# Convolution and silu of x and B tiles in two halves of columns, with the next slab's split in front

### What is the reference?

```
h = RMSNorm(x)
q, k, v, g, z, xBC, dt = split(h @ w_in)            # w_in: 1024 x 6672
y = conv_b + sum(xpad[:, i:i + t] * conv_w[i] for i in range(4))
x, B, C = split(silu(y))
a = silu(g) * dilated_attention(qknorm(q), qknorm(k), v)
s = gated_rmsnorm(ssd(x, softplus(dt), B, C), z)
x_out = x_in + concat([a, s]) @ w_out
```

### What does the change do?

For x and B tiles the first tap, the three further taps and the silu each run over columns 0 to 1023 and then 1024 to 2051, with one semaphore step for each half; the transposes of columns 0 to 1023 wait for the first half only. The first silu half stands one unit after the tile's last unit, the second two units after it. C tiles stay whole. Where the unit that starts a convolution is also the last of its slab, the copy and the subtraction of the next split stand in front of the first tap and of the convolution; before, they stood at the head of the next iteration, behind them.

```diff
@@ -76,6 +76,7 @@
 GROUPS_X = GROUPS[:6]
 GO, GB4, GE2 = 5, 6, 7
 C_FIRST = FIRST_OWN - 1
+CONV_HALF = 8 * P
 Q_TINY = 32
 SLAB = 256
 NC = SEQ // P
@@ -194,6 +195,8 @@
     is_x, is_b, is_c = (lambda m: m < KT), (lambda m: KT <= m < KT + 2), (lambda m: m >= KT + 2)
     conv_at = {m: x_last[m] + (2 if is_c(m) else 0) for m in tile_no}
     tile_at = {v: m for m, v in conv_at.items()}
+    halves = lambda m: ((C_FIRST, CW),) if is_c(m) else ((0, CONV_HALF), (CONV_HALF, CW))
+    halves_to = lambda t: sum(len(halves(w)) for w in tile_no if tile_no[w] < t)
     before = lambda m, kind: sum(1 for w in tile_no if tile_no[w] < tile_no[m] and kind(w))
     TILES_TURNED = 4
     turned_before = lambda m: TILES_TURNED * (before(m, is_x) + before(m, is_b))
@@ -348,7 +351,6 @@
         ROW_W = ROWS_ALL // ROW_PARTS
         onehot = xc[0:BUCKETS + 1, 0:ROWS_ALL]
         rows = xc_in[0:H, 0:ROWS_ALL]
-        conv_from = lambda m: 0 if m < KT + 2 else C_FIRST
         weight_col = {"q": qk_col[:, 0:1], "k": qk_col[:, 1:2]}
 
         def bank_free(engine, u):
@@ -599,14 +601,14 @@
                 m = units[u]["m"]
                 t = tile_no[m]
                 if t >= 1:
-                    act.wait_ge(conv_sum, t)
+                    act.wait_ge(conv_sum, halves_to(t))
                     act.wait_ge(tail_taken, 2 * t)
                 else:
                     act.wait_ge(cleared, 3)
                 act.copy(xc_in[:, C_S:C_S + TAPS - 1], window[:, m, :]).then_inc(window_set, 1)
 
             def first_tap(m):
-                t, first = tile_no[m], conv_from(m)
+                t = tile_no[m]
                 act.wait_ge(x_taken, x_no[x_last[m]] + 1)
                 act.wait_ge(s_taken, t + 1)
                 act.wait_ge(window_set, t + 1)
@@ -615,12 +617,13 @@
                     act.wait_ge(t_turned, turned_before(m))
                 else:
                     act.wait_ge(dt_stored, 16)
-                act.activation(xc[:, first:CW], xc_in[:, first:CW], ACTF.Identity, bias=cb[:, m:m + 1], scale=cw[:, m, 0:1]).then_inc(conv_first, 1)
-
-            def silu_x(m):
-                t, first = tile_no[m], conv_from(m)
-                act.wait_ge(conv_sum, t + 1)
-                act.activation(xc[:, first:CW], xc[:, first:CW], ACTF.Silu).then_inc(conv_act, 1)
+                for first, end in halves(m):
+                    act.activation(xc[:, first:end], xc_in[:, first:end], ACTF.Identity, bias=cb[:, m:m + 1], scale=cw[:, m, 0:1]).then_inc(conv_first, 1)
+
+            def silu_x(m, half):
+                first, end = halves(m)[half]
+                act.wait_ge(conv_sum, halves_to(tile_no[m]) + half + 1)
+                act.activation(xc[:, first:end], xc[:, first:end], ACTF.Silu).then_inc(conv_act, 1)
 
             def square_q(u):
                 i = q_no[u]
@@ -677,14 +680,16 @@
                 act.activation(weight[:, :, :], weight[:, :, :], ACTF.Exp).then_inc(weight_exp, 1)
 
             for u in range(NU + 6):
-                if u - 1 in split_after:
-                    s = split_after[u - 1]
+                if u - 1 in split_after and u - 1 not in tile_at:
                     act.wait_ge(mm_done, u)
-                    high_w(s)
+                    high_w(split_after[u - 1])
                 if u in kv_no:
                     take_k(u)
                 if u in x_no and units[u]["g"] == GO:
                     set_window(u)
+                if u in split_after and u in tile_at:
+                    act.wait_ge(mm_done, u + 1)
+                    high_w(split_after[u])
                 if u in tile_at:
                     first_tap(tile_at[u])
                 if u - 1 in q_no:
@@ -692,8 +697,9 @@
                 if u - 1 in stage_no:
                     silu_stage(u - 1)
                 for m in tile_no:
-                    if conv_at[m] == u - (1 if is_c(m) else 2):
-                        silu_x(m)
+                    for half in range(len(halves(m))):
+                        if conv_at[m] == u - 1 - half:
+                            silu_x(m, half)
                 if u == SET_UP + 2:
                     steps_of_exp()
                 if u == SET_UP + 3:
@@ -770,7 +776,7 @@
 
             def keep(m):
                 t = tile_no[m]
-                pool.wait_ge(conv_act, t + 1)
+                pool.wait_ge(conv_act, halves_to(t + 1))
                 own = with_axes(xc[:, 0:1], [[P, OWN_C], [2, PER_C]], C_FIRST + 1)
                 if is_x(m):
                     if m >= 1:
@@ -908,7 +914,7 @@
                 spread_x(L)
             def turn_tile(m, i):
                 t = tile_no[m]
-                pe.wait_ge(conv_act, t + 1)
+                pe.wait_ge(conv_act, halves_to(t) + i // 2 + 1)
                 if i < 2:
                     pe.wait_ge(x_weighed, 3 * before(m, is_x))
                     pe.wait_ge(x_owned, 2 * before(m, is_x))
@@ -1052,7 +1058,7 @@
                 at = rstd_at(unit["g"])
                 dve.wait_ge(mm_done, u + 1)
                 if u == x_first[unit["m"]] and t >= 1:
-                    dve.wait_ge(conv_sum, t)
+                    dve.wait_ge(conv_sum, halves_to(t))
                     dve.wait_ge(tail_taken, 2 * t)
                 dve.tensor_tensor(with_axes(xc_in[:, 0:1], [[group["step"], own]], TAPS - 1 + group["first"]), banks[u % BANKS][:, 0:own],
                                   rstd[:, at:at + own], ALU.mult).then_inc(x_taken, 1)
@@ -1060,18 +1066,20 @@
                     dve.tensor_tensor(xc_in[:, TAPS - 1 + C_S:TAPS + C_S], banks[u % BANKS][:, OWN:OWN + 1], rstd[:, S0:S0 + 1], ALU.mult).then_inc(s_taken, 1)
 
             def convolve(m):
-                t, first = tile_no[m], conv_from(m)
+                t = tile_no[m]
                 dve.wait_ge(x_taken, x_no[x_last[m]] + 1)
                 dve.wait_ge(s_taken, t + 1)
                 dve.wait_ge(window_set, t + 1)
                 dve.tensor_copy(tail[:, m, 0, :], xc_in[:, SEQ:SEQ + TAPS - 1]).then_inc(tail_taken, 1)
                 dve.tensor_copy(tail[:, m, 1, :], xc_in[:, C_S + 1:C_S + TAPS]).then_inc(tail_taken, 1)
-                dve.wait_ge(conv_first, t + 1)
-                for i in range(1, TAPS):
-                    if i > 1:
-                        dve.wait_ge(conv_step, (TAPS - 2) * t + i - 1)
-                    dve.scalar_tensor_tensor(out=xc[:, first:CW], in0=xc_in[:, first + i:CW + i], scalar=cw[:, m, i:i + 1], in1=xc[:, first:CW],
-                                             op0=ALU.mult, op1=ALU.add).then_inc(conv_step if i < TAPS - 1 else conv_sum, 1)
+                for half, (first, end) in enumerate(halves(m)):
+                    done = halves_to(t) + half
+                    dve.wait_ge(conv_first, done + 1)
+                    for i in range(1, TAPS):
+                        if i > 1:
+                            dve.wait_ge(conv_step, (TAPS - 2) * done + i - 1)
+                        dve.scalar_tensor_tensor(out=xc[:, first:end], in0=xc_in[:, first + i:end + i], scalar=cw[:, m, i:i + 1], in1=xc[:, first:end],
+                                                 op0=ALU.mult, op1=ALU.add).then_inc(conv_step if i < TAPS - 1 else conv_sum, 1)
 
             def steps_a():
                 dve.wait_ge(dt_in, 16 * 5)
@@ -1356,6 +1364,8 @@
                 if u - 2 in tile_at and is_x(tile_at[u - 2]):
                     differences(tile_at[u - 2])
                 if u in tile_at:
+                    if u in split_after:
+                        low_w(split_after[u])
                     convolve(tile_at[u])
 
 
```

### What did one profiled run look like?

The page is one execution under the profiler, slowest core; times in us unless marked ns, Lnnn a source line. Parts: engine busy times, 40 slices in busy tenths (PEclk is TensorE's granted clock), DMA queues, the critical chain, the costliest instruction groups (busy, mean ns, idle before and its releaser), DMA issues. The chain is left out here.

```text
span 1153.3 us, 17740 instructions; the slowest of 8 cores (1125.1 to 1153.3 us)
## 1 busy us (share of the span) xinstructions
PE 968.8 (84%) x6971; PEld 925.1 (80%) x6971; DVE 542.3 (47%) x1169; ACT 360.7 (31%) x613; POOL 142.9 (12%) x210
## 2 busy tenths in 40 slices
PE   2578589899999999899999999999063999986497
PEld 0357589799999999799999999999063998974497
DVE  0886545656454654633333333332241565636543
ACT  1653512413232223323333333332120343421231
POOL 0111000000000000033333333332200000000100
PEclk9988799998888888889999999999565898975589
DMA  9300141310331020324355355231498698922034
GB/s 255 129 1 1 52 110 29 95 50 3 76 94 42 6 74 19 106 87 114 116 157 149 97 151 163 80 113 55 118 243 242 154 220 223 294 58 74 19 131 126
DMA packets 75715, 124.72 MB, mean 108 GB/s; under 512 B 13040, under 2 KB 61984, under 8 KB 72290
## 3 DMA queue, kind: packets, MB, share of 16 engines
q1 hardware_dynamic: 72426, 119.67, 37.1%
q10 hardware_dynamic: 3208, 3.93, 1.2%
HBM read 98.23 MB, written 34.29 MB: 115 GB/s over the span
## 5 line engine op out<-in xcount | busy, mean ns | idle before, releaser
L869 PE MATMUL bank<-p_K_hi,p_w_hi 128*128 128x258 f32 (+5 forms) x592 | 195.2, 330 | 25.0 <-issue 10.8
L869 PE MATMUL bank<-p_w_hi,p_K_hi 128*128 128x256 f32 (+1 forms) x704 | 203.5, 289 | 0.0
L869 PE MATMUL bank<-p_w_hi,p_K_lo 128*128 128x256 f32 (+1 forms) x704 | 199.4, 283 | 0.0
L869 PE MATMUL bank<-p_w_lo,p_K_hi 128*128 128x256 f32 (+1 forms) x704 | 199.4, 283 | 0.0
L869 PE MATMUL bank<-p_K_lo,p_w_hi 128*128 128x258 f32 (+5 forms) x592 | 190.9, 323 | 0.0
L869 PE MATMUL bank<-p_K_hi,p_w_lo 128*128 128x258 f32 (+5 forms) x592 | 190.7, 322 | 0.0
L869 PEld LDWEIGHTS bank<-p_K_hi,p_w_hi 128*128 128x128 f32 (+1 forms) x592 | 120.2, 203 | 29.8 <-issue 18.6
L869 PEld LDWEIGHTS bank<-p_w_lo,p_K_hi 128*128 128x128 f32 (+1 forms) x704 | 131.5, 187 | 0.0
L869 PEld LDWEIGHTS bank<-p_w_hi,p_K_lo 128*128 128x128 f32 (+1 forms) x704 | 131.4, 187 | 0.0
L869 PEld LDWEIGHTS bank<-p_w_hi,p_K_hi 128*128 128x128 f32 (+1 forms) x704 | 131.4, 187 | 0.1
L869 PEld LDWEIGHTS bank<-p_K_hi,p_w_lo 128*128 128x128 f32 (+1 forms) x592 | 120.2, 203 | 3.5 <-issue 1.9
(11 more groups left out here) (269 smaller groups left out, 1739.4 us busy)
## 6 DMA issues: line engine op xcount, KB each, us to landing
p_w_raw<-w_slabs SPq DMA_DIRECT2D x26, 1024.0 KB, 6.2
a_k_high<-kT SPq DMA_DIRECT2D x32, 336.0 KB, 6.9
a_table<-bias SPq DMA_DIRECT2D x16, 545.5 KB, 9.9
ahead_w_lo_raw<-w_outT SPq DMA_DIRECT2D x16, 512.0 KB, 4.5
kT<-p_k_hi SPq DMA_DIRECT2D x8, 673.0 KB, 10.0
kT<-p_k_lo SPq DMA_DIRECT2D x8, 673.0 KB, 10.7
a_k_low<-kT SPq DMA_DIRECT2D x16, 336.0 KB, 8.6
v_all<-p_v_sb SPq DMA_DIRECT2D x8, 640.0 KB
```

Of the source, the lines that this page charges most:

```text
L869: last = pe.matmul(out, left, right, start=k == 0 and i == 0, stop=k == KT - 1 and i == 2)
```

### What were the times without the change?

| what | value |
|---|---|
| time, median of 3 runs (lowest, highest) | 1154.1 us (1150.01, 1157.19) |
| time of the profiled execution | 1155.15 us |
| its span on the slowest core, core 3 | 1153.3 us |
| spans of the 8 cores | 1125.1 to 1153.3 us |
| TensorE matmul busy | 968.8 us (84%) |
| VectorE, ScalarE busy | 542.3 us (47%), 360.7 us (31%) |
| one tap of an x tile on ScalarE, silu of it | 2.10 us, 1.91 us |
| copy and subtraction of a split | 1.90 us, 2.28 us |
| granted TensorE clock on core 3: 160 to 180, 180 to 200, 280 to 460, 500 to 520 us | 0.83, 1.00, 0.81, 1.00 |

### Faster or slower?

The kernel now needs 1.3% less time.

The changed kernel took 1138.3 us as the median of four runs (1131.9 to 1144.5), against 1153.4 us (1150.0 to 1157.2) for the kernel before: ratio 0.9865, 95% interval 0.9828 to 0.9902, so 15.1 us less.

What follows compares the result with a forecast made beforehand. TensorE was taken to bound the projection, where the change acts. The terms 9.4 + 3 + 1.7 + 2 summed to 16 us saved, all in front of the later stages, giving 1138 us, range 1127 to 1151.

Steps and rivals of the forecast that it cites:

- The stands behind the z slabs: Projection, x tiles followed by a z slab: TensorE's stands of 5.09 and 4.28 us for the split both go, 9.4 us.
- The waits for the weighed x elsewhere: Projection: next weight load and row load go out 7 us earlier, so three waits totalling 3.6 us mostly go, 3 us.
- The first tile: TensorE's 12.4 us stand: first transposes come some 5 us earlier, but VectorE's steps behind gain less; 1.7 us counted.
- The clock: TensorE's clock fell after stands (0.83 granted at 160 to 180 us), so fewer stands give back some 2 us more.
- The way to a slower time: Core 3's 0.81 clock may last through the kv slabs, costing up to 30 us, about 1168 us; slower by over 1%: 0.06.
- six as the forecast counted: VectorE, each tile: six more short instructions, said to be off the path; no time given.

### Why was the prediction right?

The main cause of the measured 15.1 us is the place of the split, not the halves. With whole tiles and the split in front alone the kernel took 1130.7 us against 1148.4 us for the kernel before, ratio 0.9876 (0.9835 to 0.9917), which is the whole change's 0.9865 (0.9828 to 0.9902) within the intervals. In the projection it gave 15.5 us of the change's 16.1 us. The halves alone, with the split behind, had ratio 0.9948 (0.9917 to 0.9980) and gave 5.8 us there, of which no more than 0.6 us is left on top of the split in front. "In the projection" here and below means the stretch from VectorE's split of weight slab 2 to that of slab 13, as the median over the cores of one profile for each kernel; the split makes a slab's high and low parts.

The forecast of 1138 us was met at 1138.3 us, and its sum of 16 us against 15.1 us. The mechanism was right, that the split behind the convolution kept TensorE and the loads waiting. But that the sum came out is in part luck: three of its terms were mis-sized, in opposite ways. It had 14.1 us from stands of TensorE that go and 2 us from its clock; measured in the projection, TensorE stood 27.0 us instead of 37.1 us, which is 10 us less, and was busy 318.6 us instead of 323.9 us with the same work, which is 5 us less. Each worth given below is time in the projection and holds what the clock gave there; 6.4, 8.3 and 1.1 us make 15.8 of the 16.1 us.

- **The stands behind the z slabs, forecast at 9.4 us, were worth about 6 us.** They are the two times at which TensorE stood for the split behind a z slab. The reading was that TensorE stood 5.09 and 4.28 us since VectorE convolved before it subtracted for the split, and both stands did go. With the split in front only at the two x slabs that a z slab follows, the projection took 6.4 us less, and the ratio was 0.9924 (0.9879 to 0.9968). The step that failed was to take the stands as gone for good: the same convolution now ends later behind the subtraction, and TensorE meets its output three or four units on. With whole tiles it stood 2.8 and 4.1 us there for the silu; in the changed kernel it stood 3.3 and 5.3 us for VectorE to weigh x, which comes behind the convolution, the z slab's results and another split. With the weighing put ahead of that split, 1.0 us of these 8.6 us was left, and the stretch that holds the first of the two waits took 4.5 us less; behind the last x slab a new wait of 6.4 us for the states came in place of the second.
- **The waits for the weighed x elsewhere, forecast at 3 us, were worth about 8 us.** The mechanism was right. The decay rows' load stood behind the next weight load in the sync engine's order, and that waited for the split. Where nothing else asked for the split early, at the other two x slabs, putting it in front took 8.3 us from the projection. Its time shows less, ratio 0.9973 (0.9930 to 1.0016), which is 8.0 us at most, so the size of 8 us rests on the profiles and not on the time. In the kernel before, sending only the row load first took 7.7 us, with a time of 1138.6 against 1148.4 us, ratio 0.9928 (0.9895 to 0.9961), where the time agrees. The term was read from the core with the lowest clock, which had 3.6 us of such waits, while core 5 had 8.1 us in four. On core 5 a stretch of lower clock came on top of a wait, as told in the last section.
- **The first tile, forecast at 1.7 us, gave 1.1 us.** TensorE's stand for it fell from 11.5 us (core 5) to 4.9 us, as the first transposes need half a tile. But the steps behind it run on VectorE, whose whole convolution became longer, 7.77 instead of 7.14 us, and TensorE stood 1.4 us and 2.8 us for what followed. From the split of slab 2 to that of slab 3 went 27.0 us instead of 28.1 us, and 26.9 us with the halves alone.
- **The clock, forecast at 2 us, gave about 5 us,** by TensorE's busy time above. On core 5 the granted clock between 290 and 300 us was 0.83 in the kernel before, behind a stand of 2.5 us, and 1.00 in the changed kernel, which has no stand there; the share of 0.17 that was missing in 10 us is 1.7 us of work at the full clock. The row that the term was taken from, 0.83 at 160 to 180 us, belongs to a stand that the change leaves: TensorE stands there for VectorE to take x from its bank, 5.3 us on core 3 before, and on core 5 6.3 us before and 6.2 us after. Fewer stands do not always mean less busy time: with the weighing ahead of the split TensorE stood 8.9 us less than in the changed kernel and was busy 2.3 us more.
- **The way to a slower time did not come.** The forecast feared that the 0.81 granted to core 3 from 280 to 460 us would last through the kv slabs once no stand broke it. The changed kernel's cores had a mean clock of 0.893 to 0.915 over the span and of 0.98 or 0.99 in the kv slabs, and these took 288.5 us against 286.3 us, which is 2 us back and not 30. The Trainium skill, "TensorE: Matmul & The Clock Gate", Part 1, names a limiter that brings a whole die to 13/16 of the clock, 0.81, when three of its cores run dense matmuls. The 0.81 of the kernel before agrees in size with that, but not in extent: only cores 2 and 3 had it from 280 to 460 us, cores 0 and 1 of the same die had 0.96, and in the changed kernel all eight cores had 0.97 to 0.99 there, with TensorE busy for over 174 of the 180 us. No run here shows what brings it on.

The halves add nothing measurable to the split in front. In the first tile's time they gain 1.0 us on it (27.0 against 28.0 us), and behind the z slabs they lose: TensorE's two waits there are 3.3 and 5.3 us with the halves and 2.8 and 4.1 us with whole tiles. The six shorter instructions take 0.63 us more than the three long ones, 0.21 us for each one added; that is three more for each tile, and not six as the forecast counted. The Trainium skill, "VectorE: DVE Perf Modes", in the section on the TRN2 errata, says that each VectorE instruction reading SBUF pays a fixed cost; the trace agrees that an added instruction costs time, and its 0.21 us also hold the semaphore step between two taps. And the second half of the silu stands on ScalarE behind the z slab's silu, which waits for VectorE to finish both halves, as ScalarE's rows on core 6 of the changed kernel show:

```profile
449.58 0.42 ACT L646 ACTIVATE p_stage<-p_stage 128x258 f32<-128x258 f32 x1 [3.13 <-DVE p_stage L1264]
449.90 1.05 ACT L626 ACTIVATE p_xc<-p_xc 128x1028 f32<-128x1028 f32 x1
```

So only the first two of the four sets of transposes come earlier. No run had the weighing first with whole tiles, so whether the halves gain anything then is open.

What stays open: how much of the 2 us that the kv slabs took longer belongs to the change; how the slowest core's 15.1 us divide behind the last split, where profiles differ by 5 us among themselves; and where the halves alone got the 4.6 us that they gave behind the first tile.

### What carries over to other kernels?

When an engine's order is changed, follow the work that was put second to its next reader, and price the wait there as well: of the 9.4 us of stands forecast to go, 6.4 us were gained, and waits of 2.8 and 4.1 us stood three or four units later. Look at what else hangs on the moved wait in every in-order queue, the DMA issuer's too: a load that stood behind another load's wait was worth 7.7 us, as much as the stands one could see. And read such waits on more than the slowest core, since one at a low clock can hide waits that the others have: in the kernel before, TensorE stood 27.3 and 32.8 us in the projection on the two cores at 0.81, and 36.3 to 41.0 us on the other six.

### What was not expected of the hardware?

A short stand of TensorE cost it more than its length, 1.7 to 1.9 times in the places read here. In the kernel before, with the row load alone sent first, TensorE stood 1.5 us instead of 4.9 us between the splits of slabs 6 and 8, and the stretch fell by 5.7 us, as medians over the cores. A stand of 2.48 us on core 5 of the kernel before, which ended at 294.64 us, shows how. The stretches of core 5 there, first of the kernel before, then with the rows first (length, then busy time and count of PE, PEld, DVE, ACT and POOL, then the granted clock, the DMA share and GB/s):

```profile
292.00:296.00 4.00, 1.52 (x9) 1.22 (x9) 3.00 (x5) 2.72 (x4) 0.00 (x0) 0.92 0.22 71
296.00:300.00 4.00, 4.00 (x24) 4.00 (x23) 1.97 (x3) 0.43 (x2) 0.74 (x2) 0.66 0.13 44
```

```profile
292.00:296.00 4.00, 4.00 (x30) 3.98 (x29) 1.09 (x2) 1.88 (x4) 0.00 (x0) 1.00 0.41 151
296.00:300.00 4.00, 4.00 (x33) 4.00 (x32) 1.89 (x3) 0.00 (x0) 0.00 (x0) 1.00 0.12 39
```

The clock fell to its lower level, 1.2 GHz, for part of both stretches behind the stand: 0.08 and 0.34 of 4 us, together 1.7 us. The stand of 3.3 us behind the first z slab of the changed kernel cost more, on core 5, than with the weighing first, where there was none:

```profile
216.00:220.00 4.00, 0.72 (x5) 0.43 (x3) 3.66 (x4) 3.67 (x7) 0.09 (x1) 0.86 0.12 10
220.00:224.00 4.00, 3.94 (x19) 3.97 (x20) 1.19 (x3) 0.00 (x0) 0.00 (x0) 0.50 0.81 284
224.00:228.00 4.00, 4.00 (x22) 4.00 (x22) 1.73 (x3) 0.00 (x0) 0.00 (x0) 0.78 0.14 46
```

```profile
216.00:220.00 4.00, 4.00 (x34) 3.98 (x33) 3.92 (x5) 3.96 (x7) 0.35 (x2) 1.00 0.08 6
220.00:224.00 4.00, 4.00 (x26) 4.00 (x25) 1.26 (x3) 0.00 (x0) 0.00 (x0) 1.00 0.82 269
```

There 0.50 and 0.22 of 4 us are 2.9 us of clock behind the stand. The Trainium skill, "TensorE: Matmul & The Clock Gate", Part 1, says that a hardware block sets the clock "based on how busy the PE has been recently", to half or full; by that rule, the trace agrees here. It is not the whole account, as the clock also fell at one place where TensorE had no stand in front of it, in the changed kernel, here on core 5:

```profile
300.00:304.00 4.00, 4.00 (x58) 3.79 (x58) 2.29 (x7) 2.79 (x3) 0.00 (x0) 1.00 0.09 23
304.00:308.00 4.00, 4.00 (x22) 4.00 (x22) 3.93 (x4) 1.94 (x2) 0.00 (x0) 0.57 0.00 0
```

What TensorE did ahead of the fall was a unit of matmuls of four columns each, from 301.64 to 304.23 us, of which this is one:

```profile
304.12 0.25 PE L875 MATMUL bank<-p_K_lo,p_w_hi 128*128 128x4 f32 x1
```

The clock fell in the same place on cores 0, 1, 3 and 5, and on the other four it stayed at 1.00. The stretch between slabs 6 and 8 took 98.9 to 99.0 us on the first four and 96.5 to 96.9 us on the others. Why the clock fell behind this unit on four cores and not on the others, no run shows.
